# Two layers with expert lookup and two mixer layers on one core: when the next stage's first four weight blocks and the constants are loaded

### What does this kernel compute?

```
q = (xc @ w_query).reshape(PEER_CHUNK, PEER_HEADS, 2, half)
s = jnp.einsum('thpk,pnk->thpn', q, sub_keys)
...                                  # top 16 of 128 x 128 experts per token and head
u = expert_down[eidx]
vv = expert_up[eidx]
act = jax.nn.gelu(jnp.einsum('td,thkd->thk', xc, u), approximate=False)
return jnp.einsum('thk,thkd->td', (g * act), vv)
```

### What was edited?

The release of the ring's places is held back for the last four blocks of each expert stage: they are put on a second list, `kept`, and are carried one by one by the first matmul of slots 253, 254 and 255 and by the first transpose of the last sums. `ENDS` holds the number of blocks up to the end of each expert stage. The load of the constants that follows the gathers now also waits until the last gather has landed; the small vectors (line 640) don't wait.

```diff
+ENDS = [sum(blocks(TILES_MIX1 + TILES_CONTEXT[m]) for m in range(l + 1)) for l in range(DEPTH)]
...
                 pool.wait_ge(bank_full, ITEMS["cout" if l == 0 else "cffo"][KD - 1] + 1)
+                m = (l + 1) * PICKS - 1
                 if l == 0:
+                    pool.wait_ge(rows_full[m % ROWS], 16 * (m // ROWS + 1))
                     pool.dma_start(lent[:, :], consts1[:, C1_FIXED:C1_N]).then_inc(sem("lent_loaded"), 16)
                 else:
                     pool.dma_start(c2[:, 0:C2_VECTORS], consts2[:, 0:C2_VECTORS]).then_inc(sem("c2_loaded"), 16)
+                    pool.wait_ge(rows_full[m % ROWS], 16 * (m // ROWS + 1))
                     pool.dma_start(c2[:, C2_VECTORS:C2_N], consts2[:, C2_VECTORS:C2_N]).then_inc(sem("c2_rest"), 16)
...
-            owed = []
+            owed, kept = [], []
...
                 for end in range(at[0] - n + 1, at[0] + 1):
                     if end % BT == 0:
-                        owed.append(block_free[(end // BT - 1) % RING])
+                        b = end // BT - 1
+                        late = any(last - RING <= b < last for last in ENDS)
+                        (kept if late else owed).append(block_free[b % RING])
...
                 def slot(n):
+                    if n >= PICKS - 3:
+                        owed.append(kept.pop(0))
...
                     for i in range(4):
+                        freed = kept.pop(0) if t == TT - 1 and a == i == 0 else None
                         transpose_to(b[:, i * P:(i + 1) * P], y_row[:, (4 * a + i) * P:(4 * a + i + 1) * P],
-                                     k1("ident"), bank_full if i == 3 else None)
+                                     k1("ident"), bank_full if i == 3 else freed)
```

### What did one profiled run look like?

One profiled execution on the slowest core, in us unless ns is written; L12 is line 12 of the kernel. 1 busy time (PEld: TensorE's weight loads), 2 busy tenths in 40 slices (PEclk: granted clock), 3 DMA queues, 4 the chain that ended last, 5 costly groups with the idle time before them and its releaser, 6 DMA issues.

```text
span 2720.7 us, 29499 instructions
## 1 busy us (share of the span) xinstructions
PE 2513.0 (92%) x9800; PEld 1710.4 (63%) x9800; DVE 1472.1 (54%) x3162; ACT 937.9 (34%) x2317; POOL 593.2 (22%) x600
## 2 busy tenths in 40 slices
PE   7899999988888979899998899999889999999999
PEld 6568655533444537677555555567346888878888
DVE  1732586799877545423867777777647200172000
ACT  2342244545544321431544445432446200062000
POOL 0000233333444410001333333433423000030000
PEclk9999999999999999999999999999999999999999
DMA  6475899999999974566999999999962444423444
GB/s 257 157 261 186 342 426 427 427 392 411 414 426 427 417 299 178 194 229 266 413 427 427 427 427 410 421 427 427 421 278 93 140 152 148 165 93 126 152 155 155
DMA packets 113647, 817.47 MB, mean 300 GB/s; under 512 B 12432, under 2 KB 14528, under 8 KB 14944
## 3 DMA queue, kind: packets, MB, share of 16 engines
q0 software_dynamic: 75136, 549.29, 48.4%
q1 hardware_dynamic: 38368, 266.35, 26.3%
HBM read 814.54 MB, written 1.05 MB: 300 GB/s over the span
## 4 chain that ended last, share of the span: by engine, by line
PE 60%; DMA 20%; DVE 11%; issue 5%; ACT 3%; POOL 0%; ACTq 0%; DVEq 0%; SPq 0%; POOLq 0%
PE work L666 43%; DMA arena<-experts,arena 19%; PE acc L666 16%; DVE arena L1938 3%; DVE arena L1754 3%; DVE arena L1841 1%; ACT L1431 1%; DVE small L1754 1%; PE work L754 1%; DMA ring<-stream 1%; ACT arena L1441 0%; POOL arena L632 0%; DVE arena L2176 0%; ACT arena L1433 0%; DMA c<-consts 0%
## 5 line engine op out<-in xcount | busy, mean ns | idle before, releaser
L666 PE MATMUL acc<-arena 128*128 128x512 f32 (+1 forms) x1900 | 896.2, 621 | 134.5 <-ACT arena L1441 133.9
L666 PE MATMUL work<-arena,ring 128*128 128x256 f32 (+2 forms) x3524 | 771.0, 380 | 6.4 <-DVE arena L2121 2.1
L666 PEld LDWEIGHTS work<-arena,ring 128*128 128x128 f32 x3524 | 669.5, 192 | 111.8 <-issue 14.4
L632 POOL DMA_INDIRECT arena<-experts,arena x512 | 530.0, 1035 | 920.8 <-PE acc L666 755.9
L666 PEld LDWEIGHTS acc<-arena 128*128 128x128 f32 (+1 forms) x1900 | 361.5, 197 | 571.9 <-issue 359.8
L1938 DVE SCALAR_TENSOR_TENSOR arena<-arena,h 128x1024 f32<-128x1024 f32 x256 | 311.9, 1225 | 192.6 <-DMA arena<-experts,arena 189.9
L1938 DVE SCALAR_TENSOR_TENSOR arena<-arena,acc 128x1024 f32<-128x1024 f32 x256 | 308.4, 1219 | 161.6 <-DMA arena<-experts,arena 148.1
L666 PE MATMUL work<-h,ring 128*128 128x256 f32 (+1 forms) x1440 | 329.6, 383 | 7.3 <-DMA ring<-stream 4.2
L666 PEld LDWEIGHTS work<-h,ring 128*128 128x128 f32 x1440 | 271.3, 195 | 72.7 <-issue 34.0
L1431 ACT ACTIVATE arena<-arena 128x2 f32<-128x2 f32 x256 | 52.0, 203 | 633.1 <-DVE arena L1938 420.1
L666 PE MATMUL work<-lent,ring 128*128 128x256 f32 x992 | 224.2, 379 | 0.0
(11 more groups left out here) (263 smaller groups left out, 1817.6 us busy)
## 6 DMA issues: line engine op xcount, KB each, us to landing
ring<-stream SPq DMA_DIRECT2D x252, 1024.0 KB, 5.0
arena<-experts,arena POOLq DMA_INDIRECT x512, 12.8
arena<-na_bias POOLq DMA_DIRECT2D x2, 2048.0 KB, 13.8
arena<-consts POOLq DMA_DIRECT2D x1, 2304.0 KB, 16.8
lent<-consts POOLq DMA_DIRECT2D x2, 1024.0 KB, 11.9
arena<-consts POOLq DMA_DIRECT2D x1, 1816.0 KB, 18.9
x<-x_in SPq DMA_DIRECT2D x1, 1024.0 KB, 5.5
xc<-ctx_in POOLq DMA_DIRECT2D x1, 1024.0 KB, 11.1
```

What stands on the lines that cost most here:

```text
L632: pool.indirect_dma_start(rows[:, m % ROWS, :], None, experts[l], bass.IndirectOffsetOnAxis(ap=expert[:, n:n + 1], axis=0))\
L666: ins = nc.tensor.matmul(o, w, r, start=start, stop=stop, **kw)
```

### How fast was the old version?

| | |
|---|---|
| runs | 2722.41, 2714.77, 2721.8 us; median 2721.8 |
| profiled execution | span 2720.7 us; the page gives no time of it beyond its span |
| TensorE matmul busy | 2513.0 us (92%) |
| VectorE, ScalarE, POOL busy | 1472.1 (54%), 937.9 (34%), 593.2 (22%) us |
| moved | 817.47 MB, mean 300 GB/s over the span |
| queue of POOL (q0), of SP (q1) | 549.29 MB (48.4% of the transfer engines' time), 266.35 MB (26.3%) |
| highest rate of a slice | 427 GB/s |
| TensorE's granted clock, mean | 0.975 |

### What happened to the run time?

Run time went down by 0.67%.

The changed kernel takes 2699.68 us (median of 4 runs, 2697.17 to 2703.5), the kernel before in the same comparison 2722.11 us. The ratio is 0.9933 with a 95% interval of 0.9915 to 0.9952, or 18 us less (13 to 23). Forecast were 19.4 us less and 2702.4 us. The two profiled executions differ by more, 2720.7 to 2695.2 us; the part on the reasons says why.

A forecast was written before the change was run, and what follows sets the result against it. Transfers at about 427 GB/s, not TensorE, were taken to bound the ends of both expert stages. Saving 9.8 us (layer 0) and 9.6 us (layer 1) from 2721.8 us gave 2702.4 us, range 2694 to 2714.

The forecast's parts named there:

- The bytes are the gain: Expert stage ends: eight blocks of 2.46 us taken out save 9.8 us plus 9.6 us, together 19.4 us.
- The cover: Gathers in the stage tails: 7.2 us of queueing per gather lets blocks pay where TensorE is full.
- The rival (6.0 + 2.8 us): Stage ends: only blocks lying where TensorE waits pay, 8.8 us less, 2713.0 us; chance 0.18.
- The rows hold the stage: Expert stages: the round of eight row buffers is the bound, gain 0, up to 4.0 us more; chance 0.10.
- The constants: Loads behind each stage's last gather: making them wait gains 0, with bounds 0 and 2.5 us a stage.
- The first weights: Start of the next stages: held loads land in time, layer 0's block 3 by 1.4 us; cost 0.
- the slower rival: First weight matmul of each stage: late weights outweigh the gain below 171 GB/s; 13.5 us slower, 2735 us; chance 0.06.

The follow-up runs named there:

- e8: Kernel before, with only every second matmul and the last issued in layer 1's long context feed-forward groups: 2718.4 us, ratio 0.9991.
- e9: Changed kernel, with only every second matmul and the last issued in layer 1's long context feed-forward groups: 2700.7 us, ratio 0.9930 to the kernel before.
- e3: Kernel before, with only the four blocks behind layer 0's gathers held back: 2708.1 us, ratio 0.9959.
- e4: Kernel before, with only the four blocks behind layer 1's gathers held back: 2709.7 us, ratio 0.9964.
- e2: Kernel before, with only the two waits of the constants on POOL added: 2718.4 us, ratio 0.9997.
- e6: Changed kernel, with all four releases of a stage riding on the transposes behind the last slot: 2705.2 us, ratio 0.9948 to the kernel before.
- e7: Changed kernel, with layer 0's context weights packed without eight zero tiles, 11 blocks not 12: 2698.7 us, ratio 0.9934 to the kernel before.
- e1: Changed kernel without the two waits of the constants on POOL, blocks still held back: 2701.3 us, ratio 0.9935 to the kernel before.
- e5: Changed kernel, with the four releases of a stage moved to slots 249 to 252: 2715.7 us, ratio 0.9994 to the kernel before.

### Why was the prediction right?

**The bytes are the gain.** Forecast were 8 x 2.46 = 19.7 us of transfer, 19.4 of it at the ends: 9.8 and 9.6. The dots show 9.9 in layer 0 (138.89 - 128.98) and 9.2 in layer 1 (215.77 - 206.61), 19.1 together, or a ratio of 0.9930. Layer 1 came 0.4 us under its term, no more than the ruler's spread. Measured were 18.2 us, in whose interval 19.1 lies.

**The cover.** The step least sure was that blocks pay where TensorE is full. The rival (6.0 + 2.8 us) falls by both tails, most clearly in layer 1, 9.2 against 2.8. In layer 1 the queue did what I had put on it: the seven gathers of slots 210 to 216 land in 11.1 us in the median where it was 17.3, so 6.2 us were used up of the 7.2 that I had. The gathers' line in both kernels (before from 1880 to 1901.8, after from 1864.5 to 1885.7):

```profile
L632 POOL DMA_INDIRECT arena<-experts,arena x7: 932/937/1800, 1880.7 to 1900.1; - x7
...
DMA to landing us min/median/max: 14.9/17.3/18.1
```

```profile
L633 POOL DMA_INDIRECT arena<-experts,arena x7: 932/938/1799, 1864.6 to 1884.1; - x7
...
DMA to landing us min/median/max: 9.7/11.1/14.1
```

Counted from the dot of slot 180, the changed kernel is 7.0 us ahead at slot 217 (forecast 7.2 for three blocks; with the 0.4 us that TensorE could give back, which I left out, it would have been their full 7.4) and 9.3 at slot 251, behind the fourth. In layer 0 nothing had to be carried out of the stretch: counted from slot 204, the dots are 2.5, 4.9, 7.5 and 9.9 us ahead at slots 223, 233, 240 and 243, each behind the place of one block, so every block pays at once, and not only the 6.0 us that I gave the stage without cover.

What was wrong is why I asked for a cover. I called those 102 us of the earlier trace rows full on both sides; e8 and e9 show that TensorE does not set the pace there, since a quarter less work on it moved nothing. Where the queue runs thin in the changed kernel, at 383 GB/s from 1880 to 1890, e9 is as slow with TensorE busy 8.24 of 10 us:

```profile
1880.00:1890.00 10.00, 8.24 (x18) 3.36 (x19) 9.62 (x22) 3.65 (x13) 5.74 (x5) 1.00 0.99 377
```

VectorE is busy 9.53 and 9.62 us of these ten; no run relieved it, so what sets the pace there stays open.

**The rows hold the stage.** This fell with e3 and e4: fewer bytes make the stage shorter, at 2.4 to 2.5 us a block.

**The constants.** Forecast 0, e2 measures 0.9997. My own evidence was circular: the pair of dots that I called undisturbed is the last pair, which I then compared with it. The trace after has the comparison, 2.33 us (974.79 to 977.12) with the constants held back. So the last gathers were not slowed by a load on the same queue behind them. The held loads take less time, 8.0 us where it was 15.7 in layer 0 (the 11.9 of the earlier trace rows is the median of two loads, one of them at the program's start) and 11.0 where it was 16.8 in layer 1. But they start later, and land 8.5 and 11.3 us behind the last dot where it was 2.4 and 5.7; nobody waited for them.

**The first weights.** Issues came within 0.6 us of the forecast releases, shifted as the last dot is. In layer 0 block 3 is issued at 984.36 and lands in 9.8 us, longer than the 9.1 forecast (998.6 to 1007.7):

```profile
L588 SPq DMA_DIRECT2D ring<-stream x1: 333/333/333, 984.4 to 984.4; - x1
DMA to landing us min/median/max: 9.8/9.8/9.8
```

So it is there at 994.16, and the projections, let go by VectorE, start at 994.57: a margin of 0.4 us, where I had 1.4. In layer 1 block 0 lands 7.5 us after 1990.98, 7.0 us before its use (forecast 6.7). The cost is 0, as said, but with luck in layer 0: e6, one step later, pays 3.5 us there. That late weights cost time is thereby shown, as the slower rival had it; its condition, a rate under 171 GB/s, was far off, since the boundary moved 297 and 383 GB/s.

The same margin is 1.4 us in e7 and 2.3 in e9, and 2.9 and 4.6 us in e1 and e3, where the constants are not held back. Block 3 lands 15.2 to 17.0 us behind the last dot with the constants held (after, e7, e9), and 15.3 and 14.0 us without (e1, e3). These five single traces suggest, and do not show, that the half of the change that gains nothing takes from the margin.

**The two rules cited.** The Trainium skill's page "DMA: Bandwidth & Descriptors" ("Where 436 GB/s comes from") holds a load from HBM to about 358 GB/s, which it works out as half of what a stack gives two cores. The trace after of this program on one core disagrees, as the one before did, with 424 and 423 GB/s over 90 and 102 us. The same page of the Trainium skill ("Rules for kernel authors") advises issuing a load early and waiting for it late. That is bounded here on both sides by e5 and e6: four slots too early gives up nearly all of the gain, one step too late some 4 us.

**The profiled pair.** It differs by 25.5 us, 7 more than the runs. Some 4.6 us of it lie ahead of anything the change touches: the first of layer 0's last eight context groups starts at 856.18 rather than 860.82. With 19.1 us in the tails and equal boundaries, 1.8 us remain: 0.5 ahead of slot 180 in layer 1, and 1.2 behind the first weight matmul of the token stage. That last length runs from 687.4 to 691.5 us over the eleven kernels, so a difference of two single profiles would have been a poor measure of this gain.

### What carries over to other kernels?

Where transfers bound the tail of a stage, a load that is not needed there costs its transfer time, here 2.3 to 2.6 us for a block of 1 MB by the dots (2.46 by the rate), even where another engine looks full: test which one binds by thinning the other. Put such loads as near behind the last landing as the first need allows, and work out that margin first, with landings under contention (6.1 to 9.8 us here, not the 5.0 of the median). A load behind the last gather on the same queue cost nothing here; holding it back gained nothing (0.9997) and put it beside the next stage's first loads.

### What did the runs show of the hardware?

The transfer engines' share does not show the rate: it reads 1.01 from 1880 to 1890 while the rate falls to 383 GB/s, and 1.00 at 401 GB/s from 1915 to 1925 in the kernel before. The rate must be read beside it.

In e5 a transfer that stalls the end of a stage costs TensorE twice, by the wait and by slower matmuls behind it. After the wait of 6.17 us the eight matmuls take 6.34 us at a granted clock of 0.58, which lies near the lower of the two levels (1.2 GHz), where the changed kernel runs them in 3.70 us at 1.00, the higher (2.4 GHz). Windows of e5, then of the changed kernel:

```profile
985.90:992.25 6.35, 6.34 (x8) 2.42 (x8) 0.00 (x0) 0.54 (x2) 0.00 (x0) 0.58 0.38 148
```

```profile
979.40:983.10 3.70, 3.70 (x8) 1.44 (x8) 0.00 (x0) 0.54 (x2) 0.00 (x0) 1.00 0.94 370
```

Layer 1 of e5 has the same behind a wait of 7.13 us: 6.62 us at 0.55. A wait of some 2.5 us before the last eight slot matmuls of layer 1 went either way: 5.40 us at 0.68 in the kernels before and after (waits of 2.52 and 2.57), 3.70 us at 1.00 in e6 (2.52). The length of that wait alone does not tell which.
